# Down projection by one level of Strassen's scheme over four groups

### What does this kernel compute?

```python
D_MODEL = 2048
D_FF = 4 * D_MODEL
...
def merge_and_mlp(x, o_nsa, o_pool, mg, w_br_nsa, w_br_pool, w_o, g_mlp, w_up, w_down):
    m = mg[:, :, 0] * (o_nsa @ w_br_nsa) + mg[:, :, 1] * (o_pool @ w_br_pool)
    x = x + m @ w_o
    h = rmsnorm(x, g_mlp)
    return x + jnp.square(jax.nn.relu(h @ w_up)) @ w_down
```

### What does the change do?

The down projection is computed like the up projection: four groups of 2048 hidden features (16 k tiles, two times 8), and in each 8 parts of 256 output features, every part one Strassen unit of 7 products. VectorE makes three sums of blocks of each squared unit (`f_sums`), and all seven moving blocks of a group are laid down in memory, each contiguous for a partition. At the entry of a group its seven blocks are fetched over the previous group's low parts, each after the product that read it last, and split by ScalarE (`next_high`) and VectorE (`next_low`) between the weight operands. The residual is no longer held in SBUF: for each part two tiles are fetched (`xt`), added and put back to memory, in every group. In the last group the square sums are made from the parts, and 14 of the 16 tiles of `x2T` are fetched back. The arrays `raw`, `w_hi` and `w_lo` are no longer used for `w_down`, which comes in 128x1024 tiles as `w_up` does.

```diff
...
 UNITS, PLAIN, PRODUCTS, RING = FF // 256, 2, 7, 4
 SUMS = UNITS - PLAIN
...
+GROUPS, PARTS = 4, D // 256
+FIRST_BLOCKS = 12
...
-    F_d = dram("ffn_scratch", [FF // P, P, TOK])
+    F_d = dram("ffn_scratch", [GROUPS, PRODUCTS, P, 8, HALF])
...
-        x2T = at("x2T", [P, KT, TOK], RX + 36864)
...
+        x2T = at("x2T", [P, KT, TOK], RX)
...
+        Fs = [at(f"ffn_sum{b}", [P, 3, HALF], RN + 3456 * b) for b in range(2)]
+        xt = at("x2_tile", [P, 2, TOK], RN)
...
+            down_v = w_down[0].rearrange("(g k j p) n -> p g j k n", k=8, j=2, p=P)
+            with sp.Fori(0, GROUPS) as g:
+                def down_load(dst, sem, j, u, h):
+                    sp.dma_start(dst[:].rearrange("p (k n) -> p k n", n=P).unsqueeze(1),
+                                 down_v[:, bass.ds(g, 1), j, :, 256 * u + P * h:256 * u + P * h + P])\
+                        .then_inc(S[sem], 16)
+                for u in range(PARTS):
+                    unit_weights(down_load, 4 * PLAIN + PRODUCTS * (PARTS * g + SUMS + u), u)
...
+            def f_store(g, k, b):
+                pool.wait_ge(S["f_made"], 8 * g + k + 1)
+                to = F_d[bass.ds(g, 1), :, :, k, :].rearrange("g b p t -> p (g b) t")
+                pool.dma_start(to[:, 0:4, :], Ft[b][:].rearrange("p a (h t) -> p (a h) t", h=2))\
+                    .then_inc(S[f"f_stored{b}"], 16)
+                pool.dma_start(to[:, 4:7, :], Fs[b][:]).then_inc(S[f"f_stored{b}"], 16)
+            def x2_put(g, d):
+                pool.wait_ge(S["f_made"], UNITS + 8 * g + d + 1)
+                for e in range(2):
+                    pool.dma_start(x2_d[2 * d + e], Ft[d % 2][:, e, :]).then_inc(S[f"f_stored{d % 2}"], 16)
+            def xt_load(d):
+                pool.dma_start(xt[:], x2_d[2 * d:2 * d + 2].rearrange("k p t -> p k t")).then_inc(S["xt_loaded"], 16)
+            def xt_next(g, d):
+                pool.wait_ge(S[f"f_stored{d % 2}"], 32 * (4 * g + 12 + d // 2 + 1))
+                xt_load(d)
+            BLOCKS = ((0, A11_lo), (5, S2_lo), (4, block_of(H_r, 1, 1)), (1, block_of(H_r, 1, 0)), (2, A12_lo),
+                      (6, block_of(H_r, 0, 1)), (3, A22_lo))
+            def block_load(g, j):
+                if j == 0:
+                    for b in range(2):
+                        pool.wait_ge(S[f"f_stored{b}"], 128 * g + 128)
+                pool.wait_ge(S["prod_done"], PRODUCTS * 8 * g + 8 * PLAIN + PRODUCTS * (SUMS - 1) + j + 1)
+                k, dst = BLOCKS[j]
+                pool.dma_start(dst.bitcast(F32) if j in (2, 3, 5) else dst[:].bitcast(F32),
+                               F_d[bass.ds(g, 1), k].rearrange("g p k t -> p (g k) t")).then_inc(S[f"blk_loaded{j}"], 16)
+            with pool.Fori(0, GROUPS - 1) as g:
+                for k in range(8):
+                    f_store(g, k, k % 2)
+            for k in range(6):
+                f_store(GROUPS - 1, k, k % 2)
+            block_load(0, 0)
+            f_store(GROUPS - 1, 6, 0)
+            for j in range(1, PRODUCTS):
+                block_load(0, j)
+            f_store(GROUPS - 1, 7, 1)
             for b in range(2):
-                pool.wait_ge(S[f"f_stored{b}"], 16 * 8)
-            pool.wait_ge(S["prod_done"], ALL_PRODUCTS - 6)
-            group_loads(0, 0)
-            pool.wait_ge(S["prod_done"], ALL_PRODUCTS - 1)
-            for b in range(2):
+                pool.wait_ge(S[f"f_stored{b}"], 16 * UNITS)
                 pool.wait_ge(S[f"x2_stored{b}"], 16 * 8)
...
+            xt_load(0)
+            for g in range(GROUPS):
+                for d in range(1, PARTS):
+                    if d == PARTS - 1 and g < GROUPS - 1:
+                        block_load(g + 1, 0)
+                    x2_put(g, d - 1)
+                    if g:
+                        xt_next(g, d)
+                    else:
+                        xt_load(d)
+                    if d == PARTS - 1 and g < GROUPS - 1:
+                        for j in range(1, PRODUCTS):
+                            block_load(g + 1, j)
+                if g < GROUPS - 1:
+                    x2_put(g, PARTS - 1)
+                    xt_next(g + 1, 0)
+            last = 8 * PLAIN + PRODUCTS * (SUMS + PARTS * GROUPS - 1)
+            for a, b, j in ((0, 8, 1), (8, 14, 5)):
+                pool.wait_ge(S["prod_done"], last + j)
+                for h in range(2):
+                    pool.wait_ge(S[f"f_stored{h}"], 32 * (4 * GROUPS + 12 + (2 if b == 8 else 4 - h)))
+                pool.dma_start(x2T[:, a:b, :], x2_d[a:b].rearrange("k p t -> p k t")).then_inc(S["x2_back"], 16)
...
+            def next_high(g, j):
+                act.wait_ge(S[f"blk_loaded{j}"], 16 * g + 16)
+                act.activation(BLOCKS[j][0], BLOCKS[j][1].bitcast(F32), ACT.Copy).then_inc(S["block_high"], 1)
...
+                    if enter is not None and j != 3:
+                        next_high(enter, j + 1 if j < 3 else j)
+                if leave is not None:
+                    next_high(leave, 0)
...
+            for u in range(SUMS - SUMS % 4, SUMS):
+                unit(u, u % 4, leave=0 if u == SUMS - 1 else None)
+            def down_unit(g, d, last=False):
+                unit(PARTS * g + SUMS + d, (SUMS + d) % 4, enter=None if d else g,
+                     leave=g + 1 if d == PARTS - 1 and not last else None, final=d if last else None)
+            with act.Fori(0, GROUPS - 1) as g:
+                for d in range(PARTS):
+                    down_unit(g, d)
+            def final_square(d):
+                f = Ft[d % 2][:]
+                act.wait_ge(S[f"f_stored{d % 2}"], 32 * (4 * GROUPS + 8 + d // 2 + 1 + 4))
+                act.activation(f, f, ACT.Square).then_inc(S["sq_ready"], 1)
+            for d in range(PARTS):
+                down_unit(GROUPS - 1, d, last=True)
+                if d:
+                    final_square(d - 1)
...
+            act.wait_ge(S["f_made"], UNITS + 8 * GROUPS)
+            act.activation(Ft[1][:], x2T[:, 14:16, :], ACT.Square).then_inc(S["sq_ready"], 1)
...
                 dve.scalar_tensor_tensor(out=f, in0=f, scalar=0.0, in1=f, op0=ALU.max, op1=ALU.mult)\
-                    .then_inc(S["f_made"], 1)
+                    .then_inc(S["f_squared"], 1)
+                f_sums(u + PLAIN, v % 2)
+            def f_sums(w, b):
+                f, e = Ft[b], Fs[b]
+                f11, f21, f12, f22 = (f[:, j, HALF * i:HALF * i + HALF] for j in range(2) for i in range(2))
+                dve.wait_ge(S["f_squared"], w + 1)
+                dve.tensor_tensor(e[:, 0, :], f21, f22, ALU.add).then_inc(S["f_summed"], 1)
+                dve.wait_ge(S["f_summed"], 3 * w + 1)
+                dve.tensor_tensor(f21, f11, f21, ALU.subtract).then_inc(S["f_summed"], 1)
+                dve.tensor_tensor(e[:, 1, :], e[:, 0, :], f11, ALU.subtract).then_inc(S["f_summed"], 1)
+                dve.wait_ge(S["f_summed"], 3 * w + 3)
+                dve.tensor_tensor(e[:, 2, :], f12, e[:, 1, :], ALU.subtract).then_inc(S["f_made"], 1)
...
+            def next_low(g, j):
+                high, low_ = BLOCKS[j]
+                dve.wait_ge(S["block_high"], PRODUCTS * g + FIRST_BLOCKS + j + 1)
+                dve.tensor_tensor(low_, low_.bitcast(F32), high.bitcast(F32), ALU.subtract).then_inc(S["block_ready"], 1)
+            def x2_add(g, d, out):
+                u = PARTS * g + SUMS + d
+                dve.wait_ge(S["c11_done"], u + 1)
+                dve.wait_ge(S["c_made"], 3 * u + 3)
+                dve.wait_ge(S["xt_loaded"], 16 * PARTS * g + 16 * d + 16)
+                dve.tensor_tensor(out, Ft[d % 2][:], xt[:], ALU.add).then_inc(S["f_made"], 1)
+            def final_add(d):
+                f = Ft[d % 2]
+                dve.wait_ge(S["sq_ready"], KT + d + 1)
+                for e in range(2):
+                    dve.wait_ge(S["sq_used"], KT + 1 + 2 * d + e)
+                    if d == 0 and e == 0:
+                        ins = dve.tensor_copy(sqsum[:], f[:, 0, :])
+                    else:
+                        ins = dve.tensor_tensor(sqsum[:], sqsum[:], f[:, e, :], ALU.add)
+                    ins.then_inc(S["sq_used"], 1)
+            def unit(u, v, again=True, more=True, enter=None, final=None, made=relu_square):
                 n0 = 4 * PLAIN + PRODUCTS * u
                 sum3(u - 1, v - 1, reuse=again)
                 dve.wait_ge(S[f"f_stored{(v - 1) % 2}"], stored(u, v))
+                if final is not None and final >= 3:
+                    dve.wait_ge(S["sq_used"], KT + 1 + 2 * (final - 2))
                 c22_out(u - 1, v - 1)
+                if enter is not None:
+                    next_low(enter, 0)
                 low(n0, v, 0, B11)
+                if final is not None and final >= 2:
+                    final_add(final - 2)
                 diff2(u)
+                if enter is not None:
+                    next_low(enter, 1)
                 low(n0 + 1, v, 1, TB)
                 c12_out(u - 1, v - 1)
```

(160 more changed lines are left out.)

65 lines of the change are left out of this document (8 added, 57 removed).

### What does the profiler show before the change?

The page is one execution under the profiler, slowest core; times in us unless marked ns, Lnnn a source line. Parts: engine busy times, 40 slices in busy tenths (PEclk is TensorE's granted clock), DMA queues, the critical chain, the costliest instruction groups (busy, mean ns, idle before and its releaser), DMA issues.

```text
span 3227.3 us, 56825 instructions
## 1 busy us (share of the span) xinstructions
PE 3145.3 (97%) x23163; PEld 3039.9 (94%) x23163; DVE 1570.8 (49%) x1788; ACT 920.9 (29%) x1222; POOL 329.0 (10%) x545
## 2 busy tenths in 40 slices
PE   7999998999999999999999999999999999999997
PEld 6999997888888889999999999999999999999996
DVE  5222423555555555333387777777743333333334
ACT  3111222333333332121143333333321112112122
POOL 3720113111111100000000000000000000000000
PEclk7999998999999999999999999999999999999998
DMA  6254454333334324444424444343363323332322
GB/s 183 72 145 122 122 142 121 96 88 98 101 95 108 86 76 128 134 121 126 129 84 129 121 118 127 107 129 118 112 223 107 108 90 107 109 118 78 107 81 69
DMA packets 453789, 366.16 MB, mean 113 GB/s; under 512 B 18349, under 2 KB 423405, under 8 KB 452494
## 3 DMA queue, kind: packets, MB, share of 16 engines
q1 hardware_dynamic: 424358, 266.42, 28.8%
q0 software_dynamic: 29360, 98.76, 10.0%
HBM read 312.80 MB, written 60.28 MB: 116 GB/s over the span
## 4 chain that ended last, share of the span: by engine, by line
PE 91%; DVE 4%; DMA 2%; issue 2%; ACT 1%; POOLq 0%; SPq 0%; POOL 0%; DVEq 0%; ACTq 0%
PE PS L1820 59%; PE PS L2196 20%; PE PS L2033 3%; PE PS L2026 2%; PE PS L2145 1%; PE PS L2012 1%; PE PS L1854 1%; DMA xn<-in_x_sample_dram 1%; DVE ffn_lo L1748 1%; PE PS L2014 1%; ACT w_hi L807 1%; PE PS L1900 1%; PE PS L2059 0%; PE PS L2115 0%; PE PS L1997 0%
## 5 line engine op out<-in xcount | busy, mean ns | idle before, releaser
L807 ACT ACTIVATE w_hi<-raw 128x2048 fp32r<-128x2048 f32 x158 | 302.5, 1915 | 1074.6 <-PE PS L1820 1049.1
L1820 PE MATMUL PS<-movA_hi,w_hi 128*128 128x288 f32 x2464 | 545.7, 303 | 12.0 <-DVE w_lo L1208 6.8
L1820 PE MATMUL PS<-movA_hi,w_lo 128*128 128x288 f32 x2464 | 529.5, 297 | 0.0
L1820 PE MATMUL PS<-movA_lo,w_hi 128*128 128x288 f32 x2464 | 529.3, 297 | 0.0
L1820 PE MATMUL PS<-ffn_hi,w_hi 128*128 128x288 f32 x2048 | 440.4, 297 | 4.6 <-DVE ffn_lo L1748 3.8
L1820 PE MATMUL PS<-ffn_lo,w_hi 128*128 128x288 f32 x2048 | 439.3, 296 | 0.0
L1820 PE MATMUL PS<-ffn_hi,w_lo 128*128 128x288 f32 x2048 | 439.3, 296 | 0.0
L1208 DVE TENSOR_TENSOR w_lo<-raw,w_hi 128x2048 fp32r<-128x2048 f32 x158 | 360.6, 2282 | 153.4 <-ACT w_hi L807 153.4
L1820 PEld LDWEIGHTS PS<-movA_hi,w_hi 128*128 128x128 f32 x2464 | 397.2, 190 | 32.0 <-issue 21.4
L1820 PEld LDWEIGHTS PS<-movA_hi,w_lo 128*128 128x128 f32 x2464 | 399.1, 190 | 0.0
L1820 PEld LDWEIGHTS PS<-movA_lo,w_hi 128*128 128x128 f32 x2464 | 398.7, 190 | 0.0
(11 more groups left out here) (326 smaller groups left out, 4702.5 us busy)
## 6 DMA issues: line engine op xcount, KB each, us to landing
b<-in_w_up_dram SPq DMA_DIRECT2D x128, 512.0 KB, 4.2
raw<-in_w_down_dram SPq DMA_DIRECT2D x64, 1024.0 KB, 5.4
raw<-in_w_in_dram SPq DMA_DIRECT2D x64, 512.0 KB, 5.0
raw<-in_w_in_dram SPq DMA_DIRECT2D x29, 1024.0 KB, 5.8
ffn_scratch<-ffn_out POOLq DMA_DIRECT2D x32, 576.0 KB, 4.0
ffn_raw<-ffn_scratch POOLq DMA_DIRECT2D x16, 1152.0 KB, 7.9
raw<-in_w_o_dram SPq DMA_DIRECT2D x16, 1024.0 KB, 6.0
mg_scratch<-zT SPq DMA_DIRECT2D x32, 288.0 KB, 2.2
```

The lines of the kernel that those rows point to most:

```text
L807: act.activation(w_hi[slot][:], raw[slot][:], ACT.Copy).then_inc(S["split_hi"], 1)
L1820: ins = pe.matmul(dst[:, h, :], w, x[:, k, HALF * h:HALF * h + HALF], start=first and j == 0 and a == 0, stop=last and j == len(ks) - 1 an ...
```

### How long did it take before?

| | before |
|---|---|
| median of 3 executions | 3231.97 us (3228.66 to 3235.92) |
| profiled execution | 3228.8 us, span 3227.3 us |
| granted TensorE clock, mean | 0.984 |
| TensorE busy | 3145.3 us (97%) |
| VectorE busy | 1570.8 us (49%) |
| ScalarE busy | 920.9 us (29%) |
| GpSimd busy | 329.0 us (10%) |
| moved by DMA | 366.16 MB, mean 113 GB/s |
| chain that ended last | 91% TensorE: 59% in `product` (L1820), 20% in `unit` (L2196) |

### What was predicted before the run?

The prediction took TensorE to bound both joined stages. From 3232 us it took 102 for fewer matmuls, added 40 for four group entries, took 5 for the old passage and added 2 at the end: 3167 us, range 3142 to 3208.

### Faster or slower?

About level: a run takes 0.26% less time than it did.

| | before | after |
|---|---|---|
| median (17 executions each) | 3231.14 us | 3223.98 us |
| ratio, 95% interval | | 0.9974 (0.9965 to 0.9982) |
| profiled execution's span | 3227.3 us | 3221.6 us |
| granted TensorE clock, mean | 0.984 | 0.972 |
| TensorE matmuls, busy us | 23163, 3145.3 | 22395, 3063.9 |

The kernel is faster by 0.26%, some 7 us, where 65 us were forecast. The 768 matmuls are gone; nearly all that they were worth has come back as waiting and as matmuls at a lower clock.

The account below looks back on a forecast made before the run.

Parts of the forecast that it names:

- 768 fewer: Down projection: Strassen needs 5376 matmuls instead of 6144, at 133 ns each worth 102 us, all on the path.
- the end of the old passage: Before the down projection: a transition with 3.83 us of idle TensorE and granted clock 0.68 goes, minus 5 us.
- the splitting of an entry: Each group's start: VectorE needs 34 us while TensorE's matmuls take 22.4 us; a good 6 us lost at least.
- 8 us of lead: At each group's start: VectorE runs some 8 us ahead of TensorE through the ring of four operands.
- the size of the entry: Start of each of four groups: fetching and splitting seven activation blocks costs 10 us each, 40 us in all.
- The way to slower that was named: At group starts: blocks come at only 130 GB/s, over 25 us each, weights stall, time near 3240 us; slower 0.05.
- The block sums: Up projection: four operations of about 0.46 us in each Strassen unit were claimed to fit into slack.
- the residual's way through memory: Down projection: the residual's traffic through memory was claimed to fit into slack, with no time added.
- The end: Kernel's last stretch, where a tile pair is added, squared and summed: claimed to get 2 us longer.

### Why was the prediction wrong?

The main cause of the outcome: the fetch of a group's seven blocks at each of the four entries into a group. It held up a weight tile, so that VectorE and then TensorE stood still. Down projection and up projection together need 768 matmuls fewer, 102 us at 133 ns. The four entries took 88.5 us back: this is the difference between the changed kernel's 1486.6 us for the Strassen units of both stages and the 1398.1 us that they took when the blocks were neither fetched nor split. Fetching alone is worth 73.2 us of it: with one eighth of each block fetched and all of it split, the units took 1413.4 us. That the weight tile carries a part of this is shown from two sides: weight rows twice as long took 23.0 us off the units, and blocks issued only after the tile had landed took 26.3 us off. The other 47 of the 73.2 us are not shown to be the tile's: with the tile in time, VectorE waited 9.4 to 10.9 us an entry for the first of the blocks instead, and the cause of that remainder, order or sheer volume, stays open.

The 88.5 us are of two kinds. TensorE stood for 68 us more (76.0 us against 7.8 with neither), and the same 10418 matmuls kept it busy for 20 us more (1411.8 against 1391.4), since at each entry it came back after the stop at a granted clock of 0.50 to 0.72 (mean of a slice of 10 us). The prediction had nothing for this second part.

- That TensorE bounds both stages at 133 ns a matmul, and that 768 fewer are worth 102 us, was right. With neither fetch nor splitting both stages took 1399.2 us from first to last matmul, 100.4 us less than the 1499.6 of the kernel before. The whole kernel took 3122.21 us beside 3233.7 us before, 111 us less; some 9 us of it lie ahead of these stages, whose first products came at 1681.5 us there and at 1690.6 us in the kernel before.
- The 5 us that were counted for the end of the old passage did not show. The passage went, but 100.4 us is less than the 107 that passage and matmuls were to bring: even with neither fetch nor splitting TensorE stood for 7.8 us in both stages, 2.9 more than before.
- That VectorE can't do the splitting of an entry in time was right, and that by itself is the small part: with the fetch cut it was 3.8 us an entry (15.3 by 4). I put it at a good 6 us, which did not follow from its own terms: 34.3 us of work less 22.4 us of matmuls less 8 us of lead are 3.9 us.
- The step that failed is the size of the entry, "I estimate 10 us an entry, 40 in all". It was 22.1 us an entry. The text had the mechanism, weights that land late while VectorE waits for them, but left it about 4 of those 10 us, with no working; the fetch cost 18.3 us an entry (73.2 by 4). What was missing is how the two queues share the DMA engines. Two stretches of 5 us show 349 block packets beside 348 weight packets, and 339 beside 338: one for one, about 5.2 KB against 0.5 KB. A tile of 512 KB that takes 4.6 us in the up projection took 25.3 to 27.4 us, and VectorE stood for 17.3 to 18.4 us at each entry. With weight rows of 1024 bytes, half as many packets for the same bytes, the wait fell to 11.8 to 13.4 us and the kernel took 3202.28 us. With blocks 1 to 6 issued only after that tile had landed it took 3195.60 us.
- The way to slower that was named, entries of over 25 us and a time near 3240 us, had the right place but not the right thing: it had the blocks come at 130 GB/s or so. Around the first entry the DMA engines gave 354 to 390 GB/s, as fast as foreseen (352 to 374); it was the other queue that came off badly.
- The block sums (TensorE busy for 498.73 of 500 us in the up projection) and the residual's way through memory (20.00 of 20 us in a stretch inside a group) did fit into slack.
- The end got longer, by 2.7 us where 2 were foreseen: from the down projection's last matmul to the end of the span it is 40.1 us (3221.6 less 3181.5) and was 37.4 us (3227.3 less 3189.9).

In sum for the profiled executions: the stages are 11.8 us shorter (100.4 gained, 88.5 lost, to 0.1 us), the end 2.7 us longer, and the start of the stages 3.4 us later, in a part that the change doesn't touch. That makes 5.7 us, the difference of the spans. With entries of 10 us, as estimated, the time would have been some 3175 us (3223.98 less 4 times 12.1).

The Trainium skill, page "DMA: Bandwidth & Descriptors", section "Queues, rings and completion order", says that a DMA engine serves its queues in turn at packet granularity. By that rule, while both queues have work, the share of a queue goes by its packet's size and not by its bytes in waiting, which is what the equal counts here show.

### What carries over to other kernels?

When a bulk fetch is put on one DMA queue beside a stream of small rows on another, cost the small stream by packets: while both have work it gets about one of its packets for each of the bulk's, here 9% of the bytes, and the transfer that ends up late may be the small one that nobody moved. Look in the row list for the transfer with the least slack (here a weight tile issued 8 us before VectorE was ready for it) before trusting a sum in bytes per second. A saving in matmuls only counts where the engines that feed them can follow through every boundary, since the stall comes back once for each group. And a stop of TensorE costs more than its length: here 68 us of standing still brought 20 us of slower matmuls with it, and the clock part stayed (1410.4 us busy against 1411.8) when the blocks were held back and it stood for 25 us less; it was nearly gone (1393.4) only when it stood for 21 us in all.

### What did the runs show of the hardware?

- With both queues in work the DMA engines moved packets of the two in equal numbers, whatever their sizes: 349 and 348 (5.2 KB and 0.5 KB), 374 and 374 (4.4 KB and 0.5 KB), 334 and 334 (4.8 KB and 1.0 KB).
- The size of GpSimd's packets hardly followed the layout in memory: going from 9216 contiguous bytes a partition to rows of 1152 bytes took them from 5.2 to 4.4 KB in the mean at an entry, and added 2048 packets to 43568 in the whole run.
- After some 10 us without work TensorE's matmuls ran at a granted clock of 0.50 (21 of them in 5.01 us busy), so each entry pays for its stall again in slow matmuls; with neither fetch nor splitting the clock stayed at 1.00 around the first entry.
